# Stick-breaking scores worked in two column pieces, with a new order of the steps

### What is the reference?

```python
for i in range(S // BLOCK):                      # BLOCK = 128, S = 512
    end = (i + 1) * BLOCK
    z = jnp.einsum('bhqd,bhkd->bhqk', qb, kh[:, :, :end]) * scale
    strict = s_pos < t_pos
    log_beta = jax.nn.log_sigmoid(z)
    log_1m = jnp.where(strict, -jax.nn.softplus(z), 0.0)
    suffix = lax.cumsum(log_1m, axis=3, reverse=True) - log_1m
    a = jnp.where(strict, jnp.exp(log_beta + suffix), 0.0)
    outs.append(jnp.einsum('bhqk,bhkd->bhqd', a, vh[:, :, :end]))
```

### What was edited?

Every step of a stick-breaking head from BS to XL is done twice, on key blocks 1 to 3 (768 columns) and then on key block 0 (512 columns), so that step 2h and step 2h+1 belong to head h. The scores of a piece may be overwritten when the same piece of the head before has been drained by XE. The suffix products of a piece are issued by the width of what they add, widest first; their number and their shapes stay. Both order lists are new, and only the end of the first layer's list is shown.

```diff
+PIECE_BLOCKS = ((1, 2, 3), (0,))
+PIECE_SUMS = [sorted(((j, jj) for j in blocks for jj in range(j, NB)), key=lambda pair: pair[1]) for blocks in PIECE_BLOCKS]
+PIECE_COLUMNS = (slice(Z_AT[1], Z_ALL), slice(0, Z_AT[1]))
+PIECES = 2 * SB_HEADS
...
-WO7 WD7 U17 CH20 TH16 TE17 SA6 GH0 GL0 BX5 SQ7 XE5 SA7 CL19 NW0 TL16 NWE0 NWD0 NWF0 BS6 MN0 BA4 VT17 BE6 MN1
-MH0 MN2 BS7 BP6 BH6 ML0 XH5 MN3 MH1 GH1 VH17 BL6 BX6 BO4 MH2 VL17 XL5 BD4 MH3 ML1 BE7 ML2 ML3 GL1 XE6 BA5 BO5
-BP7 BH7 BD5 BL7 OS0 CH21 XH6 GH2 OS1 GL2 XL6 OS2 BX7 OE0 CL20 BA6 XE7 BO6 OS3 XH7 BD6 XL7 OE1 CL21 OE2 OS4
...
+SA6 WD7 SQ7 CH20 SA7 BL11 GH0 NW0 XL9 TL16 XE10 NWE0 BS12 TE17 BX11 GL0 BA4 NWD0 NWF0 MN0 MN1 BE12 VT17 XH10
+VH17 XE11 BP12 MH0 BH12 VL17 BO4 MN2 BL12 ML0 BS13 BS14 BE13 MN3 XH11 XL10 BD4 MH1 MH2 BP13 BX12 BH13 ML1 XL11
+BS15 BA5 XE12 BL13 ML2 BX13 MH3 BO5 XH12 ML3 XE13 OS0 BE14 OS1 XL12 BD5 OE0 BE15 BP14 BH14 BL14 BP15 GH1 XH13
...
 # BS on TensorE
+                        h, s = divmod(n, 2)
...
+                        elif h:
+                            pe.wait_ge(z_drained, l * PIECES + n)
...
-                        for j in (0, 1, 3, 2):
+                        for j in PIECE_BLOCKS[s]:
...
 # BX on TensorE
-                        for j in (0, 1, 3, 2):
+                        h, s = divmod(n, 2)
+                        pe.wait_ge(sb_split, l * PIECES + n + 1)
+                        for j, jj in PIECE_SUMS[s]:
+                            at0 = Z_AT[j] + P * (jj - j)
                             for f in range(2):
...
+                                mm = pe.matmul(Z[h][:, at0:Z_AT[j] + Z_LEN[j]],
+                                               (minus_tri if jj == j else minus_one)[:, :],
+                                               sp[:, f, Z_AT[jj]:Z_AT[jj] + Z_LEN[jj]],
...
 # BE on ScalarE
+                        h, at_ = n // 2, PIECE_COLUMNS[n % 2]
+                        part = work[:, h % 2, at_]
...
-                        act.activation(work[:, n % 2], Z[n], ACT.Abs)
+                        act.activation(part, Z[h][:, at_], ACT.Abs)
                         act.drain()
-                        act.activation(work[:, n % 2], work[:, n % 2], ACT.Exp, scale=-1.0)
+                        act.activation(part, part, ACT.Exp, scale=-1.0)
                         act.drain()
-                        act.activation(work[:, n % 2], work[:, n % 2], ACT.Ln, bias=1.0).then_inc(sb_ln, 1)
+                        act.activation(part, part, ACT.Ln, bias=1.0).then_inc(sb_ln, 1)
...
```

More of the change, by code:

```diff
@@ L93 @@
 LAST_HEAD = SB_HEADS - 1
+PIECE_BLOCKS = ((1, 2, 3), (0,))
+PIECE_SUMS = [sorted(((j, jj) for j in blocks for jj in range(j, NB)), key=lambda pair: pair[1]) for blocks in PIECE_BLOCKS]
+PIECE_COLUMNS = (slice(Z_AT[1], Z_ALL), slice(0, Z_AT[1]))
+PIECES = 2 * SB_HEADS
 ORDER_0 = """
-T0 U0 AG0 T1 NP0 NA0 CH3 AG1 AG2 NAE0 NAD0 AG3 CL3 NAF0 TE0 U1 AG4 AG5 AG6 TH0 AG7 CH4 T2 TE1 U2 T3 TL0 TE2
-AG8 CL4 AG9 CH5 AG10 TH1 AG11 TL1 U3 RE2 CL5 SN0 RM2 TE3 T4 RS2 RA2 RE3 RS3 U4 TH2 TL2 T5 RM3 CH6 RA3 TE4 TH3
@@ L115 @@
[L115 to L124, removed]
@@ L125 @@
-WO7 WD7 U17 CH20 TH16 TE17 SA6 GH0 GL0 BX5 SQ7 XE5 SA7 CL19 NW0 TL16 NWE0 NWD0 NWF0 BS6 MN0 BA4 VT17 BE6 MN1
-MH0 MN2 BS7 BP6 BH6 ML0 XH5 MN3 MH1 GH1 VH17 BL6 BX6 BO4 MH2 VL17 XL5 BD4 MH3 ML1 BE7 ML2 ML3 GL1 XE6 BA5 BO5
-BP7 BH7 BD5 BL7 OS0 CH21 XH6 GH2 OS1 GL2 XL6 OS2 BX7 OE0 CL20 BA6 XE7 BO6 OS3 XH7 BD6 XL7 OE1 CL21 OE2 OS4
-CH22 CL22 BA7 BO7 OS5 BD7 CH23 OE3 CL23 GH3 CH24 CL24 OS6 OS7 NS0 GL3 NSE0 OE4 OE5 NSD0 NSF0 OE6 OE7
+CH3 T0 U0 AG0 AG1 AG2 T1 U1 CL3 NP0 CH4 AG3 CL4 NA0 NAE0 NAD0 T2 AG4 NAF0 TE0 T3 TH0 U2 AG5 TE1 AG6 TL0 CH5 U3
@@ new lines @@
+TE2 TH1 AG7 AG8 AG9 AG10 AG11 TL1 CL5 RE2 T4 SN0 U4 TE3 RE3 RM2 T5 RM3 U5 RS2 CH6 RA2 TH2 RS3 TL2 CH7 RA3 TE4
+TH3 VT4 TL3 VH4 TE5 CL6 VL4 BS0 RE5 RM5 BS1 BE0 RS5 T6 RA5 TH5 BP0 U6 CL7 TL5 WS0 BH0 TE6 WM0 CH8 BE1 T7 BL0
+WE0 BX0 CL8 VT6 BP1 WR0 VH6 BH1 CH9 U7 WN0 BL1 XE0 WT0 TE7 WH0 WL0 CH10 VL6 TH7 BX1 CL9 BS2 XH0 BE2 CH11 WS1
+WM1 WE1 XE1 CL10 WA0 TL7 T8 BP2 BH2 WR1 XH1 U8 WN1 BS3 BL2 XL0 BE3 TE8 WO0 T9 BP3 WT1 WH1 TH8 BX2 U9 WL1 WD0
+XE2 BH3 WS2 TL8 CL11 WA1 SQ0 T10 BS4 WM2 WO1 WE2 TE9 BL3 WD1 WR2 RE9 RS9 U10 BE4 WN2 BP4 WT2 CH12 WH2 TE10 BX3
@@ new lines @@
+RM9 XL1 BA0 WL2 WS3 RE10 BH4 XE3 BO0 BS5 CH13 RA9 TH9 BL4 BE5 RM10 TL9 BX4 WM3 BD0 XH2 RS10 T11 XE4 BP5 U11
+WA2 WE3 BS6 RA10 XL2 WR3 SA0 BH5 XH3 TH10 WN3 TE11 WO2 XL3 WT3 WH3 VT11 CL12 BE6 CL13 BL5 TL10 SQ1 BX5 BA1 WD2
+WL3 BP6 WS4 VH11 XE5 BO1 WM4 SQ2 WE4 BD1 WR4 WN4 BH6 T12 U12 WA3 WT4 XH4 BL6 CH14 WO3 VL11 WH4 TE12 TH12 BX6
+WL4 BS7 WS5 WD3 T13 BE7 CL14 XL4 XH5 WM5 WE5 TL12 BP7 XL5 SA1 WA4 WR5 XE6 U13 WO4 T14 TE13 WN5 SA2 CH15 WT5
+WD4 TH13 CL15 BH7 BA2 CH16 BL7 SQ3 WH5 TL13 XH6 WL5 BO2 BD2 BX7 BS8 WS6 BE8 WA5 BP8 XL6 U14 XE7 CH17 WO5 T15
@@ new lines @@
+WM6 BH8 BS9 BL8 TE14 WE6 CL16 WD5 SA3 SQ4 TH14 WR6 TL14 XH7 WN6 BE9 U15 WT6 SA4 BX8 CH18 WH6 BP9 XE8 BH9 XL7
+BA3 BO3 BS10 CL17 WL6 WS7 BL9 T16 CL18 BE10 TE15 WM7 BP10 XH8 WE7 BX9 CH19 U16 BD3 XE9 BH10 WR7 TE16 WN7 VT15
+BL10 VH15 WA6 VL15 SQ5 WO6 CL19 BS11 WT7 T17 TH16 WD6 WH7 SA5 SQ6 WL7 BE11 XL8 BP11 WA7 U17 WO7 BH11 BX10 XH9
+SA6 WD7 SQ7 CH20 SA7 BL11 GH0 NW0 XL9 TL16 XE10 NWE0 BS12 TE17 BX11 GL0 BA4 NWD0 NWF0 MN0 MN1 BE12 VT17 XH10
+VH17 XE11 BP12 MH0 BH12 VL17 BO4 MN2 BL12 ML0 BS13 BS14 BE13 MN3 XH11 XL10 BD4 MH1 MH2 BP13 BX12 BH13 ML1 XL11
@@ L129 @@
+BS15 BA5 XE12 BL13 ML2 BX13 MH3 BO5 XH12 ML3 XE13 OS0 BE14 OS1 XL12 BD5 OE0 BE15 BP14 BH14 BL14 BP15 GH1 XH13
+OS2 XL13 BX14 BA6 OE1 OS3 CH21 XE14 BH15 GH2 BO6 BL15 XH14 GL1 BX15 OE2 OE3 XE15 CL20 XH15 OS4 BD6 OE4 XL14
+XL15 OS5 CH22 BA7 BO7 CL21 CL22 BD7 OS6 CH23 OS7 NS0 GL2 GH3 CH24 OE5 CL23 NSE0 OE6 GL3 CL24 NSD0 NSF0 OE7
 """
 ORDER_1 = """
-CH3 CL3 T0 U0 NA0 T1 U1 NAE0 CH4 NAD0 NAF0 TE1 T2 CL4 TE0 RE1 TH0 RS1 CH5 U2 T3 U3 TL0 TE2 RM1 CL5 RA1 T4 RE2
-RM2 TH1 TL1 RS2 RA2 U4 TH2 T5 TE3 CH6 RE3 RM3 RS3 TL2 CL6 RA3 TH3 TE4 TL3 WS0 VT4 CH7 CL7 VH4 WM0 CH8 WE0 VL4
@@ L133 @@
[L133 to L146, removed]
+T0 NA0 NAE0 T1 U0 NAD0 U1 T2 NAF0 CH3 TE0 CH4 TH0 TL0 U2 TE1 CL3 T3 U3 TE2 RE1 CL4 RE2 RS1 RM2 RS2 CH5 RM1 RA2
+T4 RA1 CH6 TH1 CL5 TH2 TL1 TE3 TL2 U4 T5 RE3 CH7 RS3 RM3 CL6 RA3 TH3 TL3 WS0 TE4 CL7 WM0 VT4 VH4 CH8 U5 VL4 T6
@@ new lines @@
+WE0 U6 TE5 WR0 TH5 CH9 WN0 TL5 WT0 WH0 BS0 CL8 TE6 VT6 BS1 BE0 BE1 WL0 WS1 BP0 BH0 WM1 T7 BP1 CH10 WE1 BL0 U7
+WR1 VH6 CL9 WN1 BX0 VL6 BH1 TE7 BL1 WA0 T8 WT1 CL10 BX1 CH11 XE0 WO0 XH0 WH1 WL1 XE1 BS2 TH7 BS3 XH1 CL11 WS2
+U8 TL7 WD0 BE2 T9 WA1 U9 WM2 TE8 BP2 WE2 WR2 XL0 XL1 TH8 WN2 CH12 TL8 TE9 BH2 BL2 BE3 CH13 BP3 WT2 RE9 WO1 T10
+CL12 RM9 BH3 RS9 BX2 WH2 XE2 WD1 BA0 BO0 SQ0 BL3 WL2 XH2 BX3 BS4 XE3 WS3 WA2 RA9 BD0 BE4 TH9 WM3 TL9 XL2 WO2
+BS5 WD2 XH3 BP4 BE5 BH4 WE3 U10 SA0 XL3 T11 BL4 TE10 BP5 RE10 BX4 BA1 WR3 XE4 BO1 BH5 RS10 BS6 BL5 WN3 CH14
@@ new lines @@
+SQ1 WT3 RM10 WH3 U11 RA10 TH10 WL3 BE6 TL10 TE11 BX5 WS4 BD1 XE5 T12 CL13 WM4 TH11 BS7 CL14 BP6 TL11 SA1 WE4
+CH15 U12 XH4 WA3 BE7 WR4 T13 TE12 BP7 WN4 WO3 BH6 BL6 VT12 XH5 WT4 WH4 WL4 WD3 U13 SQ2 CH16 WS5 VH12 VL12 BH7
+TE13 TH13 T14 WM5 BL7 WE5 CL15 TL13 U14 WA4 WR5 XL4 BX6 WO4 SQ3 XL5 CH17 CL16 WN5 WT5 WH5 XE6 WD4 SA2 BA2 XH6
+BX7 CL17 XE7 BS8 WL5 TE14 BO2 WS6 BD2 CH18 WM6 T15 BE8 WE6 SA3 BP8 BS9 XL6 WR6 WN6 BE9 WA5 BH8 XH7 U15 SQ4 XL7
+BP9 WT6 WO5 BL8 CL18 BX8 BH9 WH6 WD5 BA3 BL9 BX9 SQ5 TH14 WL6 XE8 TE15 WS7 CH19 TL14 XE9 SA4 WM7 VT15 BO3 BS10
@@ new lines @@
+VH15 T16 XH8 BD3 U16 CL19 WE7 BE10 CH20 VL15 XH9 BS11 WA6 WR7 WN7 XL8 WT7 SA5 T17 BP10 TE16 WO6 XL9 WD6 WH7
+WL7 BE11 SQ6 BP11 BH10 BL10 WA7 WO7 BH11 VT16 WD7 SQ7 U17 VH16 GH0 BL11 TE17 SA6 SA7 BX10 TH17 NW0 BA4 VL16
+XE10 NWE0 TL17 NWD0 NWF0 GH1 BS12 MN0 BX11 BO4 MN1 BE12 XH10 XE11 MH0 MH1 MN2 BS13 BP12 ML0 BH12 MN3 BE13 BS14
+BL12 CL20 XH11 GL0 MH2 MH3 BP13 BH13 XL10 XL11 BS15 BD4 BX12 BE14 CH21 ML1 BA5 CL21 XE12 BL13 BX13 BO5 XE13
+ML2 ML3 XH12 OS0 GL1 BP14 XL12 BE15 XH13 XL13 BH14 OS1 BD5 OS2 BP15 BA6 BH15 BL14 CH22 BX14 XE14 BL15 BO6 XH14
@@ L147 @@
+OE0 BX15 GH2 OS3 OE1 XE15 GL2 OS4 BD6 XH15 CH23 XL14 XL15 BA7 OE2 OS5 BO7 CL22 OS6 OE3 BD7 NS0 CH24 GH3 OE4
+NSE0 OE5 NSD0 GL3 OE6 OS7 NSF0 OE7 CL23 CL24
 """
@@ L535, in _ @@
                     elif step == "BS":
[L537 to L543, removed]
+                        h, s = divmod(n, 2)
+                        q, k = qsb[:, h // 2 % 2, h % 2], ksb[:, h // 2 % 2, h % 2]
+                        if h == LAST_HEAD:
+                            if s == 0:
+                                pe.wait_ge(w_drained, l * W_USES + plan.w_use["NS", 0] + 1)
+                            else:
+                                pe.wait_ge(d_drained, l * DENSE + IN_TILES + 1)
+                        elif h:
+                            pe.wait_ge(z_drained, l * PIECES + n)
+                        elif s == 0:
                             pe.wait_ge(d_drained, l * DENSE + 3 + 3)
-                        if n % 2 == 0:
+                        if h == 0:
+                            pe.wait_ge(z_drained, l * PIECES + 1)
+                        if n % 4 == 0:
```

(67 more changed lines are left out.)

### What does the profiler show before the change?

How to read it: one execution, slowest core, us unless ns; L and a number is a source line. 1 busy time by engine, 2 the same in 40 slices (tenths; PEclk the granted TensorE clock), 3 DMA queues, 4 the chain that set the end, 5 groups by cost and what they waited for, 6 DMA issues and landing times.

```text
span 1199.5 us, 15304 instructions
## 1 busy us (share of the span) xinstructions
PE 1161.3 (97%) x5566; PEld 973.9 (81%) x5566; DVE 559.8 (47%) x760; ACT 569.7 (47%) x834; POOL 572.2 (48%) x292
## 2 busy tenths in 40 slices
PE   7999998989999999999999999899999999999996
PEld 5888887878888888888888889687888888888885
DVE  7756677766222222222455666768642222222225
ACT  5778887444233223133446878855331422322421
POOL 3535563574434444444644645447554444444450
PEclk9999998999999999999999999999999999999998
DMA  5212110322332323322221211112332232232322
GB/s 185 73 51 70 37 36 19 105 87 90 108 101 90 105 87 105 97 96 88 92 84 53 71 36 55 51 36 71 123 106 99 95 97 97 87 105 87 105 71 71
DMA packets 30153, 99.63 MB, mean 83 GB/s; under 512 B 3728, under 2 KB 5776, under 8 KB 30096
## 3 DMA queue, kind: packets, MB, share of 16 engines
q1 hardware_dynamic: 29664, 98.33, 24.7%
q10 hardware_dynamic: 432, 0.55, 0.1%
HBM read 96.77 MB, written 2.10 MB: 82 GB/s over the span
## 4 chain that ended last, share of the span: by engine, by line
PE 83%; ACT 4%; DVE 3%; issue 2%; POOL 2%; POOLq 2%; DMA 1%; DVEq 1%; SPq 0%; ACTq 0%
PE DW L418 23%; PE DW L420 23%; PE DW L419 23%; POOL w L905 2%; PE Z L563 2%; PE Z L570 2%; PE Z L552 1%; DMA raw<-in_weights 1%; PE DW L508 1%; PE O L582 1%; POOLq L913 1%; PE Z L418 1%; PE Z L420 1%; PE Z L419 1%; PE O L532 1%
## 5 line engine op out<-in xcount | busy, mean ns | idle before, releaser
L905 POOL TENSOR_TENSOR w<-raw,w 128x1024 fp32r<-128x1024 f32 x178 | 431.8, 2427 | 384.3 <-ACT w L675 380.0
L675 ACT ACTIVATE w<-raw 128x1024 fp32r<-128x1024 f32 x177 | 185.8, 1052 | 216.9 <-PE DW L420 195.6
L418 PE MATMUL DW<-xm,w 128*128 128x512 f32 x512 | 201.0, 393 | 5.1 <-POOL w L905 5.1
L420 PE MATMUL DW<-xm,w 128*128 128x512 f32 x512 | 199.9, 390 | 0.0
L419 PE MATMUL DW<-xm,w 128*128 128x512 f32 x512 | 199.8, 390 | 0.0
L418 PE MATMUL DW<-stage,w 128*128 128x512 f32 x512 | 199.5, 390 | 0.0
L420 PE MATMUL DW<-stage,w 128*128 128x512 f32 x512 | 199.2, 389 | 0.0
L419 PE MATMUL DW<-stage,w 128*128 128x512 f32 x512 | 199.2, 389 | 0.0
L1224 DVE TENSOR_TENSOR kf<-o 128x512 f32<-128x512 f32 x64 | 65.2, 1019 | 196.7 <-ACT o L856 196.5
L1240 DVE TENSOR_TENSOR DW<-DW,probs 128x512 f32<-128x512 f32 x62 | 43.4, 699 | 222.9 <-PE DW L420 222.9
L418 PE MATMUL DW<-xa,w 128*128 128x512 f32 x296 | 119.9, 405 | 7.8 <-DVE xa L1013 7.8
(11 more groups left out here) (216 smaller groups left out, 1644.5 us busy)
## 6 DMA issues: line engine op xcount, KB each, us to landing
raw<-in_weights SPq DMA_DIRECT2D x179, 512.0 KB, 3.3
out_x<-x SPq DMA_DIRECT2D x16, 128.0 KB, 1.9
x<-in_x SPq DMA_DIRECT2D x6, 256.0 KB, 6.3
raw<-in_weights SPq DMA_DIRECT2D x2, 256.0 KB, 4.8
x<-in_x ACTq DMA_DIRECT2D x2, 256.0 KB, 5.4
work<-in_positions SPq DMA_DIRECT2D x1, 256.0 KB, 6.8
gains<-in_gains ACTq DMA_DIRECT2D x1, 28.0 KB, 3.9
inv_freq<-in_inv_freq SPq DMA_DIRECT2D x1, 0.5 KB, 7.1
```

The lines of the kernel that those rows point to most:

```text
L418: pe.matmul(bank, w[:, slot, 0, k], rhs[:, 0, c], start=start, stop=False)
L420: mm = pe.matmul(bank, w[:, slot, 1, k], rhs[:, 0, c], start=False, stop=stop)
L675: act.activation(w[:, slot_of(at_layer), 0], raw[:, p % 2], ACT.Identity).then_inc(w_hi, 1)
L905: pool.tensor_tensor(w[:, slot, 1], raw[:, p % 2], w[:, slot, 0].bitcast(F32), ALU.subtract).then_inc(w_ready, 1)
```

### What were the times without the change?

| | before |
|---|---|
| median time | 1202.79 us |
| the profiled execution's own time | 1201.39 us |
| its span | 1199.5 us |
| PE busy | 1161.3 us (97%) |
| DVE busy | 559.8 us (47%) |
| ACT busy | 569.7 us (47%) |
| POOL busy | 572.2 us (48%) |

### What was expected?

The prediction took TensorE to bound the kernel. From 1202.8 us it took 9 us, 6 us of waiting and 3 us of clock, giving about 1193 us, between 1183 and 1204 us.

### What happened to the run time?

The edit hardly moved the run time (-0.22%).

The kernel takes 1198.52 us after the change (median of 8 runs), against 1201.37 us before it, run beside it; the ratio is 0.9978, with a 95% interval of 0.9969 to 0.9986. One of the eight executions before took 1959.26 us, and the ratio leaves it out. By the ratio the change is worth 2.6 us (1.7 to 3.7; the medians differ by 2.85), where 9 us were forecast. The profiled execution after the change took 1200.59 us, the longest of its eight, at a mean granted clock of 0.990, where the others showed up to 0.994; so the traces differ by less than the medians do.

A forecast was written before the change was run, and what follows sets the result against it.

The forecast's parts named there:

- TensorE bounds the kernel, and the wait to save is the suffix product's, mostly in the closing stretches: End of each layer's attention: TensorE, busy nearly throughout, waits 12.0 us in all for the low part of the softplus.
- About 6 of some 10 us of idle time go there: Two closing stretches: about 10.4 us of TensorE idle time, of which about half, 6 us of waiting, was expected to go.
- Another 3 us come back from the clock: Closing stretches: an estimated 4 us of matmuls stretched by the lower granted clock, of which 3 us was expected back.
- ScalarE pays, but only by limiting what the closing stretches gain: ScalarE: about 19 us more work, nearly 10 per layer, so only about half the closing stretches' idle time goes.
- ScalarE paces the closing stretches: Closing stretches: ScalarE, busy for 18 of 20 us before the change, will still pace them.
- The strongest way to the other side: Thick of the attention: ScalarE takes 10 us more per layer, TensorE waits for half, closing stretch gains little; about 1209 us.

### Why was the prediction wrong?

The main cause of the measured outcome: in the two closing stretches (from a layer's last input projection to the start of its output projection) TensorE was idle for 5.5 us less, 5.58 instead of 11.04 us, and they got 5.1 us shorter, 36.50 instead of 41.59 us. The 3 us that were booked there for a higher clock did not come in the traces, and the rest of the kernel, which the prediction had priced at nothing, took part of the gain back: in the traces above all 1.9 us between the first and the last input projection of the second layer and 1.2 us of new waits at the start of its MLP, against 0.9 us won over the same part of the first layer. So 2.6 us were left of the 9.

The price of the added instructions shows where nothing overlaps: whole heads in the old order with only ScalarE's passes split took 3.8 us more than the kernel before, with only VectorE's and GpSimd's passes split 4.3 us more, and the pieces put in place in the old lists 6.7 us more. The new lists with whole heads took 1255.32 us; only the pieces and the new lists together gain.

- *TensorE bounds the kernel, and the wait to save is the suffix product's, mostly in the closing stretches.* Right: that wait fell from 12.0 to 1.5 us. In its place came 5.1 us of waits of the next scores for the Exp (XE) that frees their columns.
- *About 6 of some 10 us of idle time go there.* Right in size: 5.5 us went.
- *Another 3 us come back from the clock.* This step failed first, and by itself is a third of the forecast. The closing stretches' granted clock went from 0.84 and 0.83 to 0.81 and 0.91, and TensorE's busy time in them, which a higher clock would have cut, from 30.55 to 30.92 us. One wait of 1.63 us was followed by 6 us at a granted clock of 0.50, 1.2 GHz; in the run that only shortened four ScalarE instructions of the second layer the same wait, 1.62 us, was not. There the first layer's closing stretch was granted 1.00 throughout, and it was only 1.2 us shorter than at 0.81, although TensorE's busy time was 2.7 us less (13.70 against 16.41 us): the rest went into waiting. So the estimate of the time that matmuls are stretched was not the time that a higher clock gives back. Over all executions the mean granted clock was 0.9920 after the change (eight) and 0.9906 for the kernel before (seventeen, run later); that allows about 0.0014 x 1200 = 1.7 us, an estimate, so a part of the 3 us may have come in executions that were not profiled.
- *ScalarE pays, but only by limiting what the closing stretches gain.* This step failed too. The added work was sized well enough (19 us forecast; the page's total rose by 14.0 us, since neighbouring instructions overlap a little), but its price was kept out of the rest of the kernel, and VectorE and GpSimd were given none. In the second layer, from the first to the last input projection, the kernel after takes 162.95 us against 161.01 us, with ScalarE busy for 124.59 us against 119.96 us and VectorE for 103.93 us against 100.67 us; the 1.9 us lost there are two fifths of what the closing stretches saved, and the two other traces of the same order and pieces show them as well (162.93 and 162.98 us). With ScalarE's passes split alone 1.2 us of them stand there, and only 0.1 us in the closing stretches. The first layer went the other way over the same part, 167.62 against 168.49 us, so the new lists give something back. Two waits for VectorE at the start of the second layer's MLP, 1.2 us, are a cost of the new lists that the prediction did not have at all. One row of cost per added instruction is plain: ScalarE's 1275 ns for 1280 columns became 847 + 633 = 1480 ns. The Trainium skill, in "VectorE: DVE Perf Modes", section "The TRN2 errata — SBUF-src ops pay a fixed extra latency per instruction", says that such an instruction from SBUF pays a fixed cost however small its tile, 224 cycles at 1.2 GHz on ScalarE, an estimate of 187 ns; the trace agrees, with 205 ns.
- *ScalarE paces the closing stretches.* Half right. Doubling four of its instructions in each stretch cost 7 to 8 us, but cutting them nearly away in the second layer left 1198.61 us. There TensorE's longest wait, 3.31 us, is for one XE that stands in ScalarE's list behind four instructions of other steps, ahead of those that were cut. So that the order of ScalarE's list holds the stretch at that point is read from the trace; no run moved that XE.
- *The strongest way to the other side: the added ScalarE work surfaces in the thick of the attention, 1209 us.* The pieces in the old lists took 1208.01 us, with 3.7 and 3.5 us more from the first to the last input projection of the two layers, new waits there for VectorE's results (2.2 us the longest) and 10.4 us left of the suffix product's wait. So the mechanism is real, and the forecast had none of it in its sum; the new lists avert most of it.

The 1193 us were also counted from 1202.8 us, the median of three executions; run beside the changed kernel, the kernel before took 1201.37 us.

What is not settled: whether the two prices, 3.8 and 4.3 us, simply add, how much of them is idle time and how much the clock that falls after it, and how much of either is left under the new lists, which no run takes apart.

### What carries over to other kernels?

Cutting a step into pieces shortens a chain but adds instructions on every engine that works on the pieces (0.2 us for each on ScalarE here); split each engine's passes alone, in place, to learn that price before counting the overlap (here 3.8 and 4.3 us against 5.1 us saved). Pieces and the order of issue are one change: here the pieces without the new lists cost 6.7 us, and the lists without the pieces, each whole step where its later piece stood, 54 us. When idle time is to be recovered, count the closing stretch and the thick of the work as two separate sums, and don't book the clock's share in full: at a granted clock of 1.00 instead of 0.81 a closing stretch here gained 1.2 us of the 2.7 us of matmul time, and waited for the rest.

### What was not expected of the hardware?

VectorE's low part of a piece (BL, two operands in SBUF) took from 678 to 2930 ns. Its total rose from 28.2 to 37.0 us, and to 36.0 us where VectorE's and GpSimd's passes alone were split in the old lists. By the times of the softplus step, whose instructions hardly vary (955 and 690 ns for the pieces, 1490 ns for the whole), splitting explains only 16 x (0.95 + 0.69 - 1.49) = 2.4 us of it. The longest, in the second layer after the change, VectorE's row first and GpSimd's at the same time below:

```profile
694.09 2.93 DVE L1159 TENSOR_TENSOR stage<-work,stage 128x512 fp32r<-128x512 f32 x1 [1.85 <-ACT stage L807]
```

```profile
694.06 5.21 POOL L921 TENSOR_TENSOR w<-raw,w 128x1024 fp32r<-128x1024 f32 x2
```

GpSimd's weight split began 0.03 us ahead of it, and one such split takes 2419 ns; with 0.69 us of work behind it that is 3.11 us, and the low part ended 2.96 us after the split began. TensorE's windowed scores then waited 0.95 us for VectorE's next results. The Trainium skill, in "SBUF — State Buffer", section "SBUF: two separate sides", states that VectorE and GpSimd share a pair of ports that one instruction holds to its end while the other blocks; this row agrees. By that rule each further VectorE instruction with two SBUF operands is one more that can be caught. In the run that only split VectorE's and GpSimd's passes the two parts of one low part took 3.70 us, again around a weight split, and TensorE's suffix product waited 2.70 us for them:

```profile
54.80 3.70 DVE L1145 TENSOR_TENSOR stage<-work,stage 128x768 fp32r<-128x768 f32 x2
```

```profile
55.47 2.47 POOL L906 TENSOR_TENSOR w<-raw,w 128x1024 fp32r<-128x1024 f32 x1 [1.32 <-ACT w L676]
```

Behind that wait the granted clock was 0.50 from 60 to 70 us.

The granted clock is not a function of the list. In the run with less ScalarE work in the second layer, the first layer's instructions and its wait (1.62 us, against 1.63) were those of the changed kernel, but its closing stretch was granted 1.00 throughout, where the changed kernel's profile shows 0.81; it took 17.14 us instead of 18.34. The lower level cost only 1.2 us there, since at the higher one TensorE was idle for 3.44 instead of 1.93 us: it came sooner to its next wait, 1.37 us for GpSimd.
